# A hybrid S5 and pooling layer: prompts' pooling behind the scan, w_out ahead of the bias sums, the samples' S5 outputs two steps sooner

### What does this kernel compute?

```python
h = layer_norm(x) * (1 + mod[:, 1]) + mod[:, 0]
z = h @ w_in + b_in                      # u_a (1024), u_b (512), g_a (1024), g_b (1024)
y_f, sf = s5_direction(u_a, s0_f, ..., reverse=False)   # 64 groups, 64 complex states each
y_b, sb = s5_direction(u_a, s0_b, ..., reverse=True)
v = gelu(y_f + y_b)
v = v * sigmoid(v @ w_glu + b_glu)
ya = v @ w_proj_a
yb = pool_mix(u_b, w_pool, pool_scale, grid_w) @ w_proj_b
tm = (sigmoid(g_a) * ya + sigmoid(g_b) * yb) @ w_out + b_out
x = layer_norm(ALPHA * x + mod[:, 2] * tm, ln1_g, ln1_b)
h2 = layer_norm(x) * (1 + mod[:, 4]) + mod[:, 3]
f = square(relu(h2 @ w_mlp1 + b_mlp1)) @ w_mlp2 + b_mlp2
x = layer_norm(ALPHA * x + mod[:, 5] * f, ln2_g, ln2_b)
```

### What does the change do?

It takes the prompts' `ub` matmuls and their evictions out of the 32 scan steps: the matmuls stand between the `y` blocks, the evictions behind the scan, and the pooling stands between the `z` blocks of the samples. Two scan steps more go ahead of the statistics of the last two tiles. The blocks that make `W0R` (`w0`, `wy`, `kern`) stand earlier on TensorE and ScalarE, and three of the eight gathers go ahead of the last two blocks of GpSimd. The copy of `W0R` to DRAM moves behind the stores of all the prompts' outputs, and VectorE waits for it ahead of the first `vgT`. Half of the loads of `vT` go behind the weights of the first `proj`. GpSimd issues both tiles of `w_out` ahead of the last two bias sums. The samples' `y` starts at step 3 of `w2`, not 5. In `proj` both gate matmuls go first, and the wait for the whole of `vgT` stands behind them. The last three steps of the samples' norm chain leave the `proj` loop. The bookkeeping of PSUM banks follows the new order and is left out here.

```diff
--- before.py
+++ after.py
@@ -16,7 +16,7 @@
 RING = 40960
 ZB = 4
 NWSEM = 21
-Y_AT = 5
+Y_AT = 3
 NXA = 8
 KB = 1024
 XSLOT = tuple(range(8)) + tuple(range(6)) + (0, 1)
...
@@ -578,14 +582,14 @@
         e.wait_ge(g_step, 64)
         for gb in range(4):
             load_y(0, gb)
-        e.wait_ge(w0_in, 1024)
-        ld(dr.w0, W0R[:], w0_out)
         for gb in range(8):
             if gb + 4 < 8:
                 load_y(0, gb + 4)
             if gb >= 4:
                 load_z(gb - 4)
             store_v(0, gb)
+        e.wait_ge(w0_in, 1024)
+        ld(dr.w0, W0R[:], w0_out)
         for gb in range(4, 8):
             load_z(gb)
         e.wait_ge(*full_at("Y", 0, 15))
@@ -766,11 +770,17 @@
                 e.dma_start(out=wpool[:].rearrange("p a b -> p (a b)"), in_=dr.w_pool[0]).then_inc(identb_band_in, 16)
             if sub == 11:
                 load_to(9)
-        e.wait_ge(*free_at("A", 1, 15))
-        for blk in range(8):
+            if sub == 13:
+                e.wait_ge(*free_at("A", 1, 15))
+                for blk in range(3):
+                    gather(blk)
+        for blk in range(3, 8):
             gather(blk)
+        load_to(tile_no[0, "glu", 1] + 1)
+        for gb in range(4):
+            load_v(gb)
         load_to(tile_no["ada", 6] + 1)
-        for gb in range(8):
+        for gb in range(4, 8):
             load_v(gb)
 
         def add_bias(hf, xs, gb, second, g_sem, g_count, done, lo, hi):
@@ -782,7 +792,7 @@
         row = 0
         for i in range(tile_no["ada", 6] + 1, tile_no[0, "w2", 7] + 1):
             load_to(i + 1)
-            for key, steps in (((0, "pb", 2), (4, 5)), ((0, "pb", 3), (8, 9)), (("ada", 9), (11, 12)), ((0, "out", 0), (14, 15))):
+            for key, steps in (((0, "pb", 2), (4, 5)), ((0, "pb", 3), (8, 9, 10, 11)), ((0, "out", 1), (13, 14))):
                 if i == tile_no[key]:
                     for step in steps:
                         e.wait_ge(mg_step, step)
@@ -953,10 +963,10 @@
                     t = e.matmul(b[:], lhsT=h[:, k, 128 * tb:128 * tb + 128], rhs=wv[:, k, :], start=(k == 0), stop=(k == 7))
                 filled(t, "ub", hf, tb)
 
-        def pooling(hf):
+        def pooling(hf, lo=0, hi=9):
             e.wait_ge(identb_band_in, 64)
             e.wait_ge(*free_at("ub", hf, 7))
-            for it in range(9):
+            for it in range(lo, hi):
                 gi, th = divmod(it, 2)
                 gs = slice(gi * 128, (gi + 1) * 128)
                 if it < 8:
@@ -1025,23 +1035,25 @@
         e.wait_ge(wz_made, 16)
         transposes("A", 1, 0, xs[1], (ln_done["A"], 8))
         w0(4)
+        w0(5)
         transposes("A", 1, 1, xs[1], (ln_done["A"], 12))
         for ct in range(3):
             ua(1, ct)
-        w0(5)
+        w0(6)
         for ct in range(3, 6):
             ua(1, ct)
-        w0(6)
+        w0(7)
         for ct in range(6, 8):
             ua(1, ct)
-        w0(7)
-        ub(0, hT[0], 0, 8)
-        pooling(0)
         ada2(0)
         ada2(1)
-        y(0, 0, 8)
+        for gb in range(8):
+            y(0, gb, gb + 1)
+            ub(0, hT[0], gb, gb + 1)
         for gb in range(8):
             z(1, gb)
+            pooling(0, gb, gb + 1)
+        pooling(0, 8, 9)
         gates(0)
         for ri in range(2):
             b = fill("fin", 0, ri)
@@ -1061,7 +1073,6 @@
                         for k in range(8):
                             t = e.matmul(b[:], lhsT=wv[:, k, 128 * mm:128 * mm + 128], rhs=chunked(vT[hf][:, k, :], th), start=(k == 0), stop=(k == 7))
                         filled(t, "glu", hf, 8 * w + 2 * mm + th)
-            e.wait_ge(vg_made, 16 * hf + 16)
             if hf == 0:
                 e.wait_ge(*free_at("pool", 0, 15))
             else:
@@ -1088,8 +1099,10 @@
                 wpb = weight_view((hf, "pb", w), 4)
                 ms, ts = slice(128 * mm, 128 * mm + 128), slice(512 * th, 512 * th + 512)
                 dense("proj", hf, 4 * p, wga, ms, h, ts)
+                dense("proj", hf, 4 * p + 2, wgb, ms, h, ts)
+                if p == 0:
+                    e.wait_ge(vg_made, 16 * hf + 16)
                 dense("proj", hf, 4 * p + 1, wpa, ms, vgT[hf], ts)
-                dense("proj", hf, 4 * p + 2, wgb, ms, h, ts)
                 dense("proj", hf, 4 * p + 3, wpb, ms, (pbT[0], pbT2)[hf], ts, 4)
                 if hf == 0 and p % 4 == 3:
                     ada2(2 + p // 4)
@@ -1351,41 +1364,43 @@
             normed("A", 1, q % 8, xsl[XSLOT[q]])
         wy(8)
         wy(9)
+        kern(4)
+        keep_p(0)
         for q in range(14, 16):
             sd("A", 1, q % 8)
-        kern(4)
         for q in range(14, 16):
             normed("A", 1, q % 8, xsl[XSLOT[q]])
-        keep_p(0)
         wy(10)
-        modulated("A", 1, 1, hT[1], sc1p, sh1)
         keep_p(1)
         wy(11)
+        kern(5)
+        modulated("A", 1, 1, hT[1], sc1p, sh1)
         ua(1, 0)
         keep_p(2)
+        wy(12)
         ua(1, 1)
-        wy(12)
         ua(1, 2)
-        kern(5)
+        wy(13)
+        kern(6)
         keep_p(3)
         ua(1, 3)
-        wy(13)
+        wy(14)
         ua(1, 4)
         ua(1, 5)
+        wy(15)
+        kern(7)
         keep_p(4)
-        kern(6)
-        wy(14)
         ua(1, 6)
-        wy(15)
         ua(1, 7)
-        kern(7)
         keep_p(5)
         keep_p(6)
-        pooling(0)
         keep_p(7)
         y(0)
-        for j in range(0, 32, 2):
-            z_out(1, j)
+        for gb in range(8):
+            for j in range(4 * gb, 4 * gb + 4, 2):
+                z_out(1, j)
+            pooling(0, gb, gb + 1)
+        pooling(0, 8, 9)
         e.wait_ge(*full_at("gt", 0, 0))
         evicted(copy(grow[:], bank("gt", 0, 0)[0:32, 0:128]), "gt", 0, 0)
         e.wait_ge(*full_at("fin", 0, 1))
@@ -1463,9 +1478,9 @@
                     e.wait_ge(*free_at("proj", hf, 4 * p - 1))
                 evicted(e.activation(out=sig[hf][1][:], in_=b[:], func=AF.Sigmoid, bias=binT[:, 20 + m:21 + m], scale=1.0), "proj", hf, 4 * p + 2)
                 keep(("proj", p))
-                if hf == 1 and p >= 9:
+                if hf == 1 and 9 <= p < 14:
                     j_step(p - 9)
-            for s in range(7 * hf, begin[7] + lag + 4):
+            for s in range(5 * hf, begin[7] + lag + 4):
                 j_step(s)
             modulated("J", hf, 1, h2T[hf], sc2p, sh2)
             if hf == 0:
@@ -1708,20 +1723,13 @@
         scan_p_steps(0, 1)
         for q in range(8, 14):
             scales("A", 1, q % 8)
-        scan_p_steps(1, 4)
+        scan_p_steps(1, 6)
         ln_stats(14)
         ln_stats(15)
-        scan_p_steps(4, 5)
+        scan_p_steps(6, 7)
         scales("A", 1, 6)
         scales("A", 1, 7)
-        scan_p_steps(5, 20)
-        e.wait_ge(hs_out, 16)
-        ub(0, 0, 3)
-        scan_p_steps(20, 22)
-        ub(0, 3, 6)
-        scan_p_steps(22, 24)
-        ub(0, 6, 8)
-        scan_p_steps(24, 32)
+        scan_p_steps(7, 32)
         ada2(0)
         ada2(1)
 
@@ -1735,6 +1743,8 @@
             e.tensor_tensor(out=gcol[:, 2 * i + 1], in0=gcol[:, 2 * i], in1=bo.unsqueeze(1).broadcast_to([128, 2, 8]), op=ALU.mult).then_inc(gcol_made, 1)
 
         gates(0)
+        e.wait_ge(hs_out, 16)
+        ub(0, 0, 8)
         for j in range(1, 32, 2):
             z_out(1, j)
 
@@ -1781,6 +1791,7 @@
                 if it == at_:
                     last_affine(0, tb)
 
+        e.wait_ge(w0_out, 16)
         for hf in range(2):
             for it in range(16):
                 m, th = divmod(it, 2)
@@ -1850,7 +1861,7 @@
                     scan_steps(12 + 2 * p, 14 + 2 * p)
                     if p % 4 == 3:
                         ada2(2 + p // 4)
-                elif p >= 8:
+                elif 8 <= p < 13:
                     if p == 8:
                         e.wait_ge(g1_in, 32)
                     j_step(p - 8)
@@ -1860,7 +1871,7 @@
                 e.tensor_scalar(out=mder[:, 1], in0=modT[:, 32:40, :], scalar1=1.0, scalar2=None, op0=ALU.add).then_inc(mod_made, 1)
                 e.wait_ge(mg_step, 16)
                 e.wait_ge(g1_in, 16)
-            for s in range(8 * hf, begin[7] + lag + 4):
+            for s in range(5 * hf, begin[7] + lag + 4):
                 j_step(s)
             for tb in range(8):
                 e.wait_ge(x1_out[tb], 16 * (hf + 1))
```

More of the change, by code:

```diff
@@ L240, in bank_order @@
     pair("w0", 4)
+    pair("w0", 5)
     use("A", 1, 8, 16)
     ua(1, 0, 3)
-    pair("w0", 5)
+    pair("w0", 6)
     ua(1, 3, 6)
-    pair("w0", 6)
+    pair("w0", 7)
     ua(1, 6, 8)
-    pair("w0", 7)
-    use("ub", 0, 0, 8)
-    pooling(0)
     use("ada2", 0, 0, 2)
     banks, turn = (0, 1, 2, 3, 4, 5, 6, 7), 0
-    use("Y", 0, 0, 16)
-    use("Z", 1, 0, 32)
+    for gb in range(8):
+        use("Y", 0, 2 * gb, 2 * gb + 2)
+        use("ub", 0, gb, gb + 1)
+    for gb in range(8):
+        use("Z", 1, 4 * gb, 4 * gb + 4)
+        pooling(0, gb, gb + 1)
+    pooling(0, 8, 9)
```

(3 more changed lines are left out.)

### What does the profiler show before the change?

One profiled execution on the slowest core, in us unless ns is written; L12 is line 12 of the kernel. 1 busy time (PEld: TensorE's weight loads), 2 busy tenths in 40 slices (PEclk: granted clock), 3 DMA queues, 4 the chain that ended last, 5 costly groups with the idle time before them and its releaser, 6 DMA issues.

```text
span 1325.5 us, 20596 instructions; the slowest of 8 cores (1301.2 to 1325.5 us)
## 1 busy us (share of the span) xinstructions
PE 1051.0 (79%) x6666; PEld 542.7 (41%) x6666; DVE 770.7 (58%) x1452; ACT 507.7 (38%) x719; POOL 297.7 (22%) x308
## 2 busy tenths in 40 slices
PE   0287528837699997767998989968999798999994
PEld 0254424425554443234443444523444344444441
DVE  7895368580265886977777601447347661361166
ACT  3274457452343231137887011216214475430000
POOL 2464654940100331000001500001044110032000
PEclk9987768965589998988999989978999889999997
DMA  9945757699966767754935385699945615734515
GB/s 204 190 105 131 200 108 178 111 233 190 284 127 142 129 111 157 154 130 103 200 69 122 86 149 142 144 220 223 202 127 86 137 65 144 126 64 112 96 32 95
DMA packets 90729, 186.51 MB, mean 141 GB/s; under 512 B 48320, under 2 KB 54272, under 8 KB 82176
## 3 DMA queue, kind: packets, MB, share of 16 engines
q0 software_dynamic: 15936, 78.42, 35.6%
q1 hardware_dynamic: 58528, 93.20, 25.5%
q10 hardware_dynamic: 16160, 13.57, 3.2%
HBM read 219.29 MB, written 40.08 MB: 196 GB/s over the span
## 4 chain that ended last, share of the span: by engine, by line
PE 49%; DVE 24%; DMA 10%; issue 9%; ACT 4%; ACTq 1%; SPq 1%; DVEq 1%; POOLq 0%
PE psum L852 22%; PE psum L1145 10%; PE psum L1134 4%; PE psum L1062 3%; PE psum L1079 3%; DMA v<-YgP 2%; PE psum L846 2%; DVE RS L1760 2%; DVE T1S L1756 2%; DVE T1S L1753 2%; DMA vT<-v 2%; DMA s5wS<-u 2%; DVE psum L1702 1%; DVE T2S L1754 1%; DVE T1P L1699 1%
## 5 line engine op out<-in xcount | busy, mean ns | idle before, releaser
L852 PE MATMUL psum<-h2T,wring 128*128 128x512 bf16 x1024 | 224.6, 382 | 6.5 <-ACT h2T L1183 6.5
L1145 PE MATMUL psum<-wring,hid 128*128 128x512 bf16 x768 | 171.9, 386 | 6.7 <-ACT hid L1401 4.2
L852 PEld LDWEIGHTS psum<-h2T,wring 128*128 128x128 bf16 x1024 | 100.6, 99 | 129.6 <-issue 11.4
L1145 PEld LDWEIGHTS psum<-wring,hid 128*128 128x128 bf16 x768 | 75.5, 99 | 100.2 <-issue 14.1
L1414 ACT ACTIVATE rl<-psum,bias 128x512 f32<-128x512 f32 x128 | 87.3, 684 | 70.5 <-PE psum L852 65.1
L1888 DVE TENSOR_TENSOR rl<-psum,gate 128x512 f32<-128x512 f32 x32 | 22.1, 691 | 152.4 <-PE psum L1145 131.0
L852 PE MATMUL psum<-hTP,wring 128*128 128x512 bf16 x384 | 94.5, 395 | 5.0 <-DVE vgT L1789 2.4
L708 POOL DMA_DIRECT2D wring<-w x32 | 17.1, 535 | 348.3 <-PE psum L852 236.7
L1876 DVE TENSOR_TENSOR hid<-rl 128x512 bf16<-128x512 f32 x48 | 41.8, 883 | 58.0 <-ACT rl L1414 58.0
L1062 PE MATMUL psum<-vT,wring 128*128 128x512 bf16 x256 | 58.6, 393 | 10.4 <-DMA vT<-v 10.4
L1645 DVE CAST ZS<-psum 128x512 bf16<-128x512 f32 x24 | 16.4, 690 | 85.1 <-PE psum L917 85.1
(11 more groups left out here) (228 smaller groups left out, 2017.4 us busy)
## 6 DMA issues: line engine op xcount, KB each, us to landing
wring<-w POOLq DMA_DIRECT2D x32, 1024.0 KB, 10.1
wring<-w_ada POOLq DMA_DIRECT2D x12, 1024.0 KB, 16.5
xsl<-xin SPq DMA_DIRECT2D x16, 512.0 KB, 9.6
xj<-xin SPq DMA_DIRECT2D x128, 64.0 KB, 2.4
x1s<-xj SPq DMA_DIRECT2D x16, 512.0 KB, 5.5
xf<-x1s SPq DMA_DIRECT2D x16, 512.0 KB, 8.2
yout<-xf SPq DMA_DIRECT2D x128, 64.0 KB, 11.1
wy<-WYb ACTq DMA_DIRECT2D x16, 256.0 KB, 3.7
```

Source lines behind the costliest of these rows:

```text
L852: t = e.matmul(b[:], lhsT=wv[:, k, cols], rhs=rhs[:, k, ts], start=(k == 0), stop=(k == nk - 1))
L1145: t = e.matmul(b[:], lhsT=hid[:, 8 * ks + k, tb * 128:(tb + 1) * 128], rhs=wv[:, k, :], start=(ks == 0 and k == 0), stop=(ks == 3 and k == 7))
```

### How fast was the old version?

| | |
|---|---|
| median of 3 runs | 1315.83 us (1315.25 to 1407.57) |
| profiled execution | 1326.6 us, span 1325.5 us (slowest core; the others from 1301.2) |
| PE busy | 1051.0 us (79%) |
| DVE busy | 770.7 us (58%) |
| ACT busy | 507.7 us (38%) |
| POOL busy | 297.7 us (22%) |
| granted TensorE clock, slowest core | 0.891 |
| chain that ended last, by engine | PE 49%, DVE 24%, DMA 10%, issue 9%, ACT 4% |

### What happened to the run time?

New time over old: 0.9888, so faster.

The kernel after takes 1303.08 us, median of 21 runs, where the kernel before took 1318.03 us in 21 runs beside it. The ratio is 0.9888, 95% interval 0.9873 to 0.9902: 1.1% faster, some 15 us, a third of the 45 us that were forecast, and outside the range. The ratio leaves out the slow runs, four of the kernel before and one of the kernel after, which took 1392 us and more.

What follows compares the result with a forecast made beforehand. It took VectorE's scan, DMAs and the order of waits on GpSimd and ScalarE to bound the affected waits. 20 + 11 - 10 + 11 + 8 + 5 = 45 us, so 1316 becomes 1271 us, 8 in 10 between 1248 and 1297.

Steps and rivals of the forecast that it cites:

- The scan, 20 us: Prompts' scan: about 16 us out without `ub` waits and evictions, most of a 6.73 us token-tile wait covered; 20 us taken.
- The outputs' stores, 11 us: Prompts' outputs: ScalarE loses 17.70 us to one output store; moving the copy of W0R behind the stores gains 11 us.
- 10 us back ahead of `glu`: Copy ahead of the last four `z` loads, half the `vT` loads behind weights, pooling on ScalarE: 10 us lost.
- w_out ahead of the bias sums, 11 us: `out` no longer waits 12.51 us for its weights, since GpSimd issues that load before the bias sums: 11 us gained.
- The samples' `glu`, 8 us: The samples' `glu` no longer waits 10.4 us for `vT`: 8 us gained.
- Gates first and a shorter chain in `proj`, 5 us: In `proj`: saves 8 us of ScalarE's 13.38 us wait for the x1s store, leaving 5 after a later first transpose.
- The clock, in the range only: A denser TensorE may be granted less clock; counted only in the range, with no size given.
- a pile of copy, weights and pooling ahead of `glu`: Between `y` and `glu`: holds last `vT` loads, loses the early gain and more, later gains become VectorE waits; about 1345 us.

### Why was the prediction too high?

**The main cause.** The early part of the change, which the forecast counted at 21 of its 45 us (20 for the scan, 11 for the output stores, 10 handed back), is worth nothing that can be measured. Its later parts are the load of `w_out` ahead of the bias sums, the order of `proj` with fewer norm steps in it, and the samples' outputs two steps sooner. Put into the kernel before by themselves, they gave a ratio of 0.987 (0.983 to 0.991), some 17 us; the whole change gave 0.9888 (0.9873 to 0.9902), some 15 us. The early part, the prompts' pooling behind the scan with all that went with it, brings the first matmul of the prompts' outputs (`y`) forward by 22.7 us (296.5 us with the later parts alone, 273.8 us with all) and hands 20 of them back before `glu` (365.1 and 362.5 us).

**Where the early gain went.** Directly behind the outputs the kernel after issues the 2 MB copy of W0R, then the loads of the last four blocks of the samples' state inputs (`z`), and the weights of the first `proj` in the same few microseconds. These loads landed 32.3 us after issue, where they took 6.1 us before; TensorE stood 26.6 us in one piece in the middle of `z`. The copy was put there by the edit, and the forecast named it. The weights came there by themselves: they overwrite bytes of the ring that the `ub` matmuls read, and GpSimd waited for the last of these and issued them from 314.33 us on, where before the last three had gone out at 298 to 299 us. With the copy behind the `z` loads `glu` started 3.9 us sooner, with the weights behind the `vT` loads no sooner, with both 12.4 us sooner, and the `z` loads landed in 7.7 us. So copy and weights are to blame together, and the kernel with both moved took 0.9808 (0.9778 to 0.9839) of the time before, about 10 us less than the kernel after. That is about half of what was lost: with both moved TensorE still waited 17.9 us for `z` loads, in four pieces, and why is not shown; and VectorE, which now waits for the late copy, started its first product for `proj` (`vgT`) 10.6 us behind the first `glu` matmul instead of 4.0.

The Trainium skill, on the page "DMA: Bandwidth & Descriptors", section "Issuing engines are not separate DMA queues", says that DMAs issued by ScalarE, SyncE or GpSimd run on the same 16 DMA engines and interleave. These runs agree: the weights came from GpSimd and the `z` loads from SyncE, and moving the copy alone or the weights alone left the loads at 24.2 and 19.7 us.

Point by point, by the terms of the forecast:

- **The scan, 20 us.** Right. The scan's idle stretch for the `ub` matmuls is gone, and `y` starts 22.7 us sooner than with the later parts alone.
- **The outputs' stores, 11 us.** Wrong. The 17.70 us wait for one store is gone from the chain, but from the first `y` matmul to the last block it takes 36.3 us, 38.1 before and 37.2 with the later parts alone: about 1 us. Two steps failed. The forecast laid the store's wait to the copy of W0R, but the copy had landed at 301 us and that store was issued at 310; what was in flight until 327 us were weights of 1.75 MB issued at 298 to 299 us. In the kernel after these weights too were out of the way and the wait is gone; which of the changes did that was not run apart. And the `ub` matmuls went from the scan's stretch into this one, 1.83 us between two `y` blocks, so that TensorE sets the pace that the stores had set; the forecast had no term for them there.
- **10 us back ahead of `glu`.** The direction was right and the size was half: from the last `y` block to `glu` it takes 52.4 us, with the later parts alone 31.4, so 21 us. The forecast priced the copy, the weights and the pooling in passing. Copy and weights meet the `z` loads in one stretch, in which TensorE waits 26.6 us for DMAs. The pooling is not what it waits for: ScalarE sat idle for 25.45 us in that wait. Nor did the change push half of the `vT` loads behind the weights, as the forecast has it: before, all eight stood behind them in GpSimd's order, and the change moved four ahead.
- **w_out ahead of the bias sums, 11 us.** Right within the noise. With the bias sums put back in front the kernel lost 8.7 us, give or take 4, and TensorE waited 8.7 us for w_out again.
- **The samples' `glu`, 8 us.** Wrong. The wait for `vT` was 10.4 us and is 11.7. I took it that the `y` blocks end too late. With the first of them at step 5 again they end 18 us later and `glu` starts only 1.8 us later, at the same total time. The step that failed: the earlier blocks wait on ScalarE. It evicts the last outputs behind a norm step, for which it waited 14.36 us on VectorE's statistics of the prompts' `w2` outputs, so SyncE waited 16.7 us for the last output (7.3 us with step 5) and issued the loads of `vT` right behind it, at 837 us. The last of them then took 27.8 us to land, on the slowest core with step 5 19.4 us; why these loads are slower is not shown.
- **Gates first and a shorter chain in `proj`, 5 us.** Too low, and not for the reason given, so the sign is partly luck. The 13.38 us wait for the store of x1s, part of which was to be saved, is 13.59 us. From the samples' first `glu` matmul to the first `out` matmul it takes 85.3 us instead of 91.8, from there to the last `out` matmul 77.5 instead of 83.0. These two differences, 12 us by the traces, were not run apart, and the trace of before is from an execution some 9 us above its median.
- **The clock, in the range only.** It did not fall: 0.891 before and 0.904 after on the slowest core, with TensorE busy for 79% and 80% of the span.

The forecast named the way in which it went wrong, a pile of copy, weights and pooling ahead of `glu` that eats the whole early gain, but joined it to a loss of the later gains too. Those held, so the time fell between.

### What carries over to other kernels?

A transfer moved out of one wait has to be followed to where it is issued next: list everything that is then issued in the same few microseconds, on every queue, and add up its bytes ahead of the load that ends the wait. The list includes loads that no edit touches, if what they wait for has moved: here the weights that overwrite bytes of a moved matmul. Before a wait is laid to a transfer, look in the trace whether that transfer had not landed already. An engine that reaches a stage 23 us sooner gains nothing if that stage ends with loads whose issue or landing is set by something else, so price a chain at its last wait. Work that is "taken out" of a stage is work put into another, and it is free only where that stage has an idle engine, not where the engine that will do it becomes the pace.

### What did the runs show of the hardware?

TensorE's granted clock in the stretch of the prompts' outputs (`y`) was 0.50 before (301 to 343 us, broken by waits for stores and loads), the lower of the two levels, 1.2 GHz, and 1.00 after (281.5 to 312 us), the upper one, 2.4 GHz. There the `ub` matmuls stand in the breaks and TensorE is busy throughout; a group of 16 `y` matmuls takes 1.00 us against 1.86 us. So the `ub` matmuls cost less than they seem: seven of their eight groups, some 14 us, stand ahead of the last `y` block, and the stretch up to it takes 36.3 us, with the later parts of the change alone and no `ub` matmuls in it 37.2. A `y` block with its `ub` group takes 4.60 us at the upper level (from 286.20 us on), and the first `y` block, alone and at the lower level, took 4.87 us (from 273.66 us on). That the `ub` matmuls are what raised the clock is argued and not shown, since the 17.70 us wait for a store went away too. Behind the 26.6 us wait in `z` the stretch from 348 to 364 us ran at 0.64.

Windows of all engines, before (us, busy and count of PE, PEld, DVE, ACT and POOL, clock, DMA share, GB/s):

```profile
301.00:318.00 17.00, 16.27 (x150) 13.36 (x151) 0.00 (x0) 3.62 (x6) 0.00 (x0) 0.50 0.99 173
318.00:343.00 25.00, 18.98 (x164) 15.21 (x163) 0.00 (x0) 4.34 (x8) 2.15 (x4) 0.50 0.99 256
```

The same, after:

```profile
281.50:312.00 30.50, 30.50 (x330) 20.04 (x330) 4.84 (x7) 7.43 (x13) 2.16 (x4) 1.00 0.94 270
...
322.00:348.00 26.00, 0.25 (x6) 0.28 (x8) 0.00 (x0) 1.03 (x2) 0.54 (x1) 0.57 1.01 226
348.00:364.00 16.00, 12.58 (x175) 10.05 (x172) 5.44 (x8) 9.87 (x18) 0.00 (x0) 0.64 0.51 167
```

In the second of these windows, from 322 to 348 us, the DMA engines are busy throughout (1.01) at 226 GB/s while no compute engine does more than 1.03 us of work.
